# Three regions of a two-block transformer kernel reordered: the start-up loads, the prefill of scratch rows, and the entry of the first FFN

## The diff under test

The 14 small loads of GpSimd that nothing needs at once come after all token tiles have landed. ScalarE loads the table of its square root ahead of the first tile, and the second weight unit is split ahead of the second half of the transposed tiles. The rows of `y_rows` are filled in eight copies of 1 MB, spread over the second block. The first FFN of layer 0 multiplies tokens 0 to 255 first, with the transposes of tiles 2 and 3 between, and then tokens 256 to 511. The diff, cut to its core:

```diff
+            def set_unused(part):
+                r = 2 * SEQ + part * 2 * P
+                rows(y_rows[r:r + 2 * P, :], A["x"][0, 0:2 * P, :], s_yset)
+
             rows(ident[:, :], A["c_ident"], s_first)
             rows(gcol[:, :, :], A["c_gains"], s_first)
+            for t in range(TOK):
+                pool.wait_ge(s_x[t], 16)
             rows(countw[:, :, :], A["c_count"][:, 0:16].partition_broadcast(P), s_const)
...
                 gain_row(0, 2 * l + 1)
-                if l == 0:
-
-                    for r in range(2 * SEQ, CHUNKS * P, SEQ):
-                        rows(y_rows[r:r + SEQ, :], A["x"][0], s_yset)
...
                     rows(O0r[to, res, :], O[0][fr, t, :], s_residue)
                     rows(stat0[to, :, 8 * res:8 * res + 8], ast2[fr, 0:3:2, 8 * t:8 * t + 8], s_residue)
+                if t:
+                    set_unused(t - 1)
             pool.wait_ge(bias_used, 1)
             gate_bias(1, 1)
+            set_unused(3)
...
             pool.wait_ge(bias_used, 5)
             gate_bias(0, 1)
+            set_unused(7)
...
+                def into_by_halves():
+                    for part in range(2):
+                        at_ = slice(2 * P * part, 2 * P * part + 2 * P)
+                        for j in range(4):
+                            if part == 0:
+                                pe.wait_ge(bank_free[j], w.uses[j])
+                            for half in range(2):
+                                s = (w.unit + half) % RING
+                                if j == 0:
+                                    pe.wait_ge(split_done, w.unit + half + 1)
+                                    for tile in (2 * part, 2 * part + 1):
+                                        wait_left(half, tile)
+                                for kk in range(4):
+                                    k, w0 = 4 * half + kk, kk * 512 + j * P
+                                    last = product(bank[j][:, at_], whi[:, s, w0:w0 + P], wlo[:, s, w0:w0 + P],
+                                                   nThi[:, k, at_], nTlo[:, k, at_], k == 0, k == KT - 1)
+                                if part and j == 3 and not half:
+                                    last.then_inc(first_half, 1)
+                            if part:
+                                last.then_inc(bank_full[j], 1)
+                            elif j < 2:
+                                turn_tile(m - 1, 2 + j, 4)
...
-                into(0)
+                if first_tiles:
+                    into_by_halves()
+                else:
+                    into(0)
...
-                if l < LAYERS - 1:
-                    for t in (2, 3):
-                        turn_tile(2 * l + 1, t, 4)
-                else:
+                if l == LAYERS - 1:
                     memory_products(2 * l + 1)
-                place["uses", l] = list(c.uses)
-                groups(GROUPS1, 2 * l + 2)
+
+                turns = l < LAYERS - 1
+                place["uses", l] = [n + (turns and b >= 4) for b, n in enumerate(c.uses)]
+                groups(GROUPS1, 2 * l + 2, turns)
...
             act.wait_ge(eps_set, 2)
+
+            nc.scalar.activation(sel8[:, 0:2], eps[:, :], ACT.Sqrt)
             square(0, 0, c.x[0])
...
             first_hi(3, 0)
+            split_to(2)
             act.wait_ge(bank_free[7], 1)
...
-            act.wait_ge(s_yset, 16 * (CHUNKS * P // SEQ - 2))
+            act.wait_ge(s_yset, 16 * (CHUNKS - 8) // 2)
...
             first_lo(2, 0)
             first_lo(3, 0)
+            split_to(2)
             for t in range(TOK):
                 first_lo(t, 1)
```

More of the change, by code:

```diff
@@ L668, in _ @@
                     rows(stat0[to, :, 8 * res:8 * res + 8], ast2[fr, 0:3:2, 8 * t:8 * t + 8], s_residue)
+                if t:
+                    set_unused(t - 1)
             pool.wait_ge(bias_used, 1)
             gate_bias(1, 1)
+            set_unused(3)
             pool.wait_ge(bias_used, 2)
             gate_bias(2, 0)
+            set_unused(4)
             pool.wait_ge(kept_done, 1)
@@ L678, in _ @@
             gate_bias(2, 1)
+            set_unused(5)
             pool.wait_ge(bias_used, 4)
             gate_bias(0, 0)
+            set_unused(6)
             pool.wait_ge(bias_used, 5)
             gate_bias(0, 1)
+            set_unused(7)
             pool.wait_ge(sum_done, 2 * TOK)
@@ L918, in head_turns, with groups @@
                 last.then_inc(bank_full[b], 1)
-            def groups(n, m):
+            def groups(n, m, first_tiles=False):
                 w = groups_begin(c, n)
+                if first_tiles:
+                    w.uses = [n_ + (b >= 4) for b, n_ in enumerate(w.uses)]
+                def into_by_halves():
[20 more added lines that the diff above has]
+                                turn_tile(m - 1, 2 + j, 4)
                 def into(g):
```

## What the kernel has to compute

```python
def first_block(x, ...):
    for i in range(2):
        xn = rmsnorm(x, norm1_g[i])
        proj = xn @ w_in[i]                       # q, k, v, u and two gates
        ...
        merged = sigmoid(g_a) * pool_out + sigmoid(g_b) * attn_out
        x = x + merged @ w_out[i]
        hn = rmsnorm(x, norm2_g[i])
        gate, up = jnp.split(hn @ w_ffn_in[i], 2, axis=-1)
        x = x + (jax.nn.silu(gate) * up) @ w_ffn_out[i]
    return x

def second_block(h, ...):
    n = rmsnorm_2(h, g_mix)
    ...                                           # three attentions, gates, output projection
    h = h + hier_moe(rmsnorm_2(h, g_ffn), ...)    # top 2 of 16 experts
    return rmsnorm_2(h, g_final)
```

## Baseline

| | before |
|---|---|
| median of 3 runs | 2668.46 us |
| profiled execution, its time | 2672.38 us |
| its span in the profile | 2670.5 us |
| TensorE (PE) busy | 2535.0 us, 95% of the span |
| VectorE (DVE) busy | 1482.2 us, 56% |
| ScalarE (ACT) busy | 1082.7 us, 41% |
| GpSimd (POOL) busy | 103.0 us, 4% |
| DMA moved | 336.26 MB, mean 126 GB/s |
| share of PE in the chain that ended last | 85% |

### One profiled run, no edit

One profiled execution on the slowest core, in us unless ns is written; L12 is line 12 of the kernel. 1 busy time (PEld: TensorE's weight loads), 2 busy tenths in 40 slices (PEclk: granted clock), 3 DMA queues, 4 the chain that ended last, 5 costly groups with the idle time before them and its releaser, 6 DMA issues.

```text
span 2670.5 us, 32432 instructions
## 1 busy us (share of the span) xinstructions
PE 2535.0 (95%) x12034; PEld 2093.5 (78%) x12034; DVE 1482.2 (56%) x2354; ACT 1082.7 (41%) x1762; POOL 103.0 (4%) x135
## 2 busy tenths in 40 slices
PE   7999999999999999999999999999998999699995
PEld 5877877888878778888888878778886788578884
DVE  4545644444455445663444453667755445689985
ACT  5454423222224454342222233343343323377773
POOL 1000001000000000000000000010000001001111
PEclk9999999999999999999999998999998999899997
DMA  5212263222322212334222222212111324399994
GB/s 173 80 63 72 99 205 100 94 94 95 104 84 80 78 56 75 103 125 138 94 94 94 95 70 77 93 62 84 64 64 52 112 89 126 136 347 397 399 392 177
DMA packets 154503, 336.26 MB, mean 126 GB/s; under 512 B 12578, under 2 KB 59810, under 8 KB 153760
## 3 DMA queue, kind: packets, MB, share of 16 engines
q1 hardware_dynamic: 142496, 287.62, 31.2%
q0 software_dynamic: 9600, 38.85, 4.5%
q10 hardware_dynamic: 2304, 8.39, 0.8%
HBM read 319.03 MB, written 23.10 MB: 128 GB/s over the span
## 4 chain that ended last, share of the span: by engine, by line
PE 85%; DVE 7%; ACT 4%; issue 2%; DMA 2%; SPq 0%; ACTq 0%; POOL 0%; DVEq 0%; POOLq 0%
PE bank L834 25%; PE bank L836 25%; PE bank L835 25%; ACT whi L1444 2%; PE bank L1204 2%; DVE wlo L1957 2%; PE bank L992 1%; PE bank L1176 1%; PE bank L1016 1%; DMA raw<-in_w_out 1%; PE bank L1191 1%; PE bank L856 1%; DMA x<-in_x 1%; ACT p L1737 1%; DVE win L2172 1%
## 5 line engine op out<-in xcount | busy, mean ns | idle before, releaser
L1957 DVE TENSOR_TENSOR wlo<-raw,whi 128x2048 fp32r<-128x2048 f32 (+2 forms) x177 | 399.4, 2259 | 542.4 <-ACT whi L1444 541.9
L834 PE MATMUL bank<-whi,nThi 128*128 128x512 f32 (+1 forms) x1408 | 582.7, 414 | 9.9 <-DVE wlo L1957 9.6
L1444 ACT ACTIVATE whi<-raw 128x2048 fp32r<-128x2048 f32 (+2 forms) x177 | 333.6, 1888 | 612.4 <-PE bank L836 588.4
L836 PE MATMUL bank<-whi,nTlo 128*128 128x512 f32 (+1 forms) x1408 | 555.2, 394 | 0.0
L835 PE MATMUL bank<-wlo,nThi 128*128 128x512 f32 (+1 forms) x1408 | 553.5, 393 | 0.0
L834 PE MATMUL bank<-nThi,whi 128*128 128x512 f32 x864 | 341.4, 395 | 1.0 <-DVE nTlo L1985 1.0
L836 PE MATMUL bank<-nThi,wlo 128*128 128x512 f32 x864 | 337.9, 391 | 0.0
L835 PE MATMUL bank<-nTlo,whi 128*128 128x512 f32 x864 | 337.7, 391 | 0.0
L834 PEld LDWEIGHTS bank<-whi,nThi 128*128 128x128 f32 x1408 | 278.6, 198 | 71.5 <-issue 14.0
L836 PEld LDWEIGHTS bank<-whi,nTlo 128*128 128x128 f32 x1408 | 278.1, 197 | 56.0
L835 PEld LDWEIGHTS bank<-wlo,nThi 128*128 128x128 f32 x1408 | 279.6, 199 | 46.1
(11 more groups left out here) (411 smaller groups left out, 3628.3 us busy)
## 6 DMA issues: line engine op xcount, KB each, us to landing
raw<-in_w_in SPq DMA_DIRECT2D x144, 512.0 KB, 4.6
rawx<-in_w SPq DMA_DIRECT2D x96, 512.0 KB, 7.8
raw<-in_w SPq DMA_DIRECT2D x96, 512.0 KB, 6.7
raw<-in_w_ffn_in SPq DMA_DIRECT2D x88, 512.0 KB, 4.6
raw<-in_w_ffn_out SPq DMA_DIRECT2D x44, 512.0 KB, 4.0
raw<-in_w_out SPq DMA_DIRECT2D x24, 512.0 KB, 4.7
raw<-in_w_gate SPq DMA_DIRECT2D x24, 512.0 KB, 4.3
y_rows<-ysb ACTq DMA_DIRECT2D x16, 512.0 KB, 8.0
```

Of the source, the lines that this page charges most:

```text
L834: nc.tensor.matmul(o, lh, rh, start=first, stop=False)
L836: return nc.tensor.matmul(o, ll, rh, start=False, stop=last)
L1444: return nc.scalar.activation(whi[:, s, 0:width], raw[:, s, 0:width], ACT.Copy)
L1957: return v.tensor_tensor(wlo[:, s, 0:width], raw[:, s, 0:width], whi[:, s, 0:width].bitcast(F32), ALU.subtract)
```

## Measured

New time over old: 0.9946, so faster.

The kernel after takes 2653.92 us (median of five runs, 2652.75 to 2658.85), against 2668.46 us before (also five runs): 14.5 us less, a ratio of 0.9946 with a 95% interval of 0.9935 to 0.9957. The forecast was 2648.5 us. The traced execution of after has a span of 2652.0 us, 18.5 us shorter than the traced one of before. Single executions of one kernel differ by some 6 us, so the parts are told from the traces and the whole from the medians.

The account below looks back on a forecast made before the run. The prediction took TensorE, busy for 95% of the span, to bound the kernel. Its terms, 10 + 6 + 5 - 1.5, made about 20 us, for a forecast of 2648.5 us with a range of 2641 to 2657 us.

Parts of the forecast that it names:

- What bounds the kernel: Whole kernel: TensorE, busy for 95% of the span; idle or lower-clock time removed in layer 0 should reach the end.
- The start: Kernel start: earlier tiles, square-root table and second weight-unit split save 10 us, with 1 us allowed for delayed constants.
- the products were to start 2.5 us sooner: Kernel start: earlier token tiles and the early square-root table should start the products about 2.5 us sooner.
- The 1 us allowed for delayed constants: Kernel start: 1 us allowed in the 10 us gain because GpSimd's small constant loads come later.
- The output projection: Layer 0's output projection: without the DRAM-to-DRAM copy, 3.6 us of TensorE standing and a lower-clock stretch go; 6 us gained.
- the other idle time nearby: Near layer 0's output projection: TensorE's idle time on softmax work, beyond the 3.6 us of standing, should stay.
- The FFN entry: Layer 0's first FFN: token halves save 3 us of idle time and 2 to 3 us of clock, together 5 us.
- the wait for tiles 2 and 3: Layer 0's FFN entry: multiplying tokens 0 to 255 first covers this wait, while that for tile 1 remains.
- The forecast's 0.114 us: First FFN group: a half-width matmul takes about 0.114 us, half of 0.227, so doubling their count costs little.
- this slow stretch: Layer 0's FFN entry: clock of 0.53 over 432 to 436 us; 2 to 3 us of clock gained.
- The cost of the spread copies: Second block: eight 1 MB copies fall where weight loads have slack; 1.5 us allowed.

## Afterwards

### Why the prediction was right in direction and range, and 5 us too fast

**The cause of the gain.** Two of the parts made nearly all of it. Spreading the copies of the scratch rows over the second block gave 9.2 us when it was done alone (2658.76 us against 2667.94 us). Splitting the second weight unit before the second half of the transposed tiles gave most of the start: with that split alone undone the kernel took 2662.16 us, 5.8 us under its kernel before, where the whole change gained 14.5 us. Multiplying the first FFN group by token halves gave nothing; it took about 2 us of this back in the traces.

**What bounds the kernel: right.** The forecast took every idle or slow microsecond of TensorE in the first layer to reach the end. The trace gained 16.1 us by the first FFN, kept 16.2 us at the start of the second block a thousand microseconds later, and the medians differ by 14.5 us.

**The start, forecast at 10 us: right in size, 9.6 us in the trace, and right about the split; luck helped the number.** With the split late the 6.0 us wait returned, the clock fell to 0.54, and the first transposes of the mixer started at 54.3 us instead of 46.9 us. One term was too large: the products were to start 2.5 us sooner and started 1.1 us sooner (14.00 us instead of 15.12 us). Part of what made up for it was not forecast: six of the first products instead of nine ran at the lower clock (0.6 us). The 1 us allowed for delayed constants came near by luck: TensorE has a new wait of 1.3 us, but for VectorE's order of work. It splits two units ahead of the layer's tables, and without the load wait the same 1.3 us stood. The trace of after also has one of the earlier starts: kernels with the same start code reached those transposes at 46.8, 48.2 and 48.6 us, so the gain over 56.5 us is 7.9 to 9.7 us. Holding back the small loads made the last tile land at 12.1 us instead of 20 us, and brought nothing that can be measured: without that wait the kernel took 2654.77 us, with it 2653.92 us.

**The output projection, forecast at 6 us: right in mechanism, too small.** The forecast counted 3.6 us of standing for the late weight unit and the slow stretch after it, and put the other idle time nearby down to softmax work that would stay. It did not stay: of 5.35 us of idle time in 15 us, 1.7 us was TensorE waiting for a gate that ScalarE made late, because ScalarE itself had stood 21.2 us for the weight unit. After the change those 15 us of work ran without idle time and at full clock, and the stretch from the first mixer's transposes to the last ones of the branch sum fell from 330.5 to 322.0 us. With the copies put back it took 331.6 us and the kernel 2665.81 us.

**The FFN entry, forecast at 5 us gained: wrong, and the step that failed.** Covering the wait for tiles 2 and 3 did work, for 1.8 us: 5.65 us of idle time ahead of the first FFN matmul became 3.86 us, since the wait for tile 1 remained at 2.7 us. Against it stand three things that the forecast left out or made too small.
- The signal that frees the first weight unit comes 1.4 us before the end of the group instead of halfway through it. ScalarE's next split waits for it, with its activation for the first banks queued behind, so TensorE stands 2.5 us for that activation, and some six matmuls behind it run at the lower clock (0.427 us each instead of 0.227 us, 1.2 us). With the activation put ahead of the split, that wait disappeared, the stretch from the last transposes to the second FFN product fell from 91.9 to 86.3 us, and the kernel took 2650.40 us (the interval of its ratio to before overlaps that of the whole change, so the wait is shown by the trace and not by the time). About 3.7 us of those 5.6 us are this effect (2.5 + 1.2); the rest is a clock that also held up earlier. The 1.2 us are not certain to return: with the second weight unit split late, the same 2.5 us wait stood and the clock behind it did not fall.
- A half-width matmul takes 0.120 us, not half of 0.227 us. Over 192 of them that is 192 x (0.120 - 0.1135) = 1.2 us. The forecast's 0.114 us was an average that held cheaper transposes.
- The clock still fell at the entry: 15 half-width matmuls started 0.213 us apart, which cost 15 x 0.093 = 1.4 us. The forecast had this slow stretch, 2.5 us in the trace of before, vanish.

The sum, from these: 1.8 us saved in standing and 1.1 us in the first slow stretch, against 2.5 + 1.2 + 1.2 us, is a loss of 2.0 us. The traces give 91.9 - 89.9 = 2.0 us, and with the single-pass entry put back the stretch was 89.4 us and the kernel took 2653.28 us. That time alone doesn't tell the two apart.

**The cost of the spread copies, allowed at 1.5 us: nothing seen.** In the trace of after the eight copies are issued between 1771 and 2191 us. The two traces are 16.2 us apart ahead of them (first copy of `O` out of a bank, 1746.1 us against 1762.3 us) and 17.9 us apart behind them (first transposes of the second block's branch sum, 2212.2 us against 2230.1 us), so nothing is lost on the way. No weight unit there is late.

**The total.** With the entry at -2 instead of +5, the projection at 8.5 instead of 6 and no cost in the second block, the forecast's own sum gives 9.6 + 8.5 - 2.0 = 16.1 us. The medians show 14.5 us with an interval of roughly 11.5 to 17.3 us (0.0043 and 0.0065 of 2668.46 us). The time lay within the range, since three of the misses partly cancelled.

**The last 2.3 us of the traced pair.** The traced execution of after gains another 2.3 us between 2024 us and the end, and 1.7 us of them lie in one place. Behind the same wait of 3.2 us for the low part of an activation (`yTlo`), these are the first matmul and the one during which the spacing leaves the lower clock, in the trace of before and then of after:

```profile
2027.43 0.77 PE L834 MATMUL bank<-whi,yThi 128*128 128x512 f32 x1 [3.22 <-DVE yTlo L2482]
...
2036.53 0.43 PE L834 MATMUL bank<-whi,yThi 128*128 128x512 f32 x1
```

```profile
2011.18 0.76 PE L844 MATMUL bank<-whi,yThi 128*128 128x512 f32 x1 [3.20 <-DVE yTlo L2524]
...
2016.86 0.43 PE L844 MATMUL bank<-whi,yThi 128*128 128x512 f32 x1
```

The lower clock lasted 9.1 us in before and 5.7 us in after. In the trace with the copies put back into the first layer it also lasted 5.7 us, and that trace gains 1.6 us on before there as well, so this isn't the work of the copies.

**Open.** The other 0.6 us, and why the lower clock lasts longer in one execution than in another, weren't tested. The starts of identical code, 1.8 us apart, have the same two signs: the first product starts between 13.8 and 14.7 us, and the lower clock behind it ends between 16.7 and 19.5 us.

### What to carry to other kernels

A bulk copy that nothing needs soon should go where the weight loads have slack, in small pieces; its cost shows as another queue's late transfer and, behind that, as every result of the engine that waited in order, so count all idle time behind such a wait and not only the wait that names it. When a product is cut in halves to start sooner, look at what signals move to its end: a release that used to come midway now comes last, and everything queued behind it on another engine comes later too. A transfer that lands sooner helps only if its tile was the one that TensorE waited for.

### What the runs showed of the hardware that had not been expected

Full-width and half-width fp32r matmuls start 0.227 us and 0.120 us apart at full clock, that is 13.7 ns and 13.3 ns over the 213.3 and 106.7 ns that 512 and 256 columns take at 2.4 GHz: nearly the same addition at both widths, so cutting an instruction in two adds it twice. At the lower clock they are 0.427 and 0.213 us apart, which is just the columns at 1.2 GHz. The Trainium skill, page "TensorE: Matmul & The Clock Gate", section "Back-to-back issue gap", gives for the isolated gap between two matmuls columns / 1.2 GHz at the lower clock, which agrees, and columns / 2.4 GHz plus 2.5 ns at the higher one, and says that in a stream where each matmul has its own weight load, as here, both set the spacing. Here the addition is about 13.5 ns, and the measurement decides.

The same wait of TensorE does not always cost the same clock. Behind the 2.5 us wait for ScalarE's activation at the FFN entry, six matmuls ran at the lower clock in the trace of after and none in that of the kernel whose second weight unit was split late; behind the 3.2 us wait in the second block the lower clock lasted 9.1 us in the trace of before and between 3.7 and 5.7 us in the seven others. So a gain of one or two microseconds between two traces has to be looked for in the granted clock first.
